# The probabilities of an attention block turned by DMA transposes in place of TensorE transposes

### What is the reference?

```python
# attention: 16 heads of 64, 4 key/value heads, blocks of 128 queries, each sees 256 keys
scores = jnp.einsum('bnqkgd,bnskd->bnkgqs', q, kb) * (HEAD_DIM ** -0.5)
scores = jnp.where(mask, scores + bias, -jnp.inf)
m = jnp.maximum(jnp.max(scores, axis=-1, keepdims=True), sink)
p = jnp.exp(scores - m)
denom = jnp.sum(p, axis=-1, keepdims=True) + jnp.exp(sink - m)
probs = (p / denom).astype(v.dtype)
o = jnp.einsum('bnkgqs,bnskd->bnqkgd', probs, vb)
...
# gated MLP, the bulk of the work
u = h @ w_in                      # 1024 -> 5632
c = conv3(u) + conv_b
y = (c[..., :D_FF] * jax.nn.silu(c[..., D_FF:])) @ w_out
```

### What does the change do?

The steps `t` and `tc` go. SyncE gets a step `tr` for each unit, at slot s+3 of TensorE's list, which waits for GpSimd's scaling and issues one transposing DMA of 128x1024 bf16 from SBUF to SBUF. `pv` waits for two of them. `P`, which the exponential writes, has two buffers where it had four; the scaling writes to a buffer of its own (`Pn`, two of them) and waits for the transposing DMA of two units before; the exponential waits for the scaling of two units before. `PT` has two buffers where it had one.

```diff
-            put(pe, s + 4, ("t", m, 2 * w), ("t", m, 2 * w + 1))
-            put(dve, s + 3.5, ("tc", m, 2 * w), ("tc", m, 2 * w + 1))
+            put(pe, s + 3, ("tr", m, 2 * w), ("tr", m, 2 * w + 1))
...
-        P = [R[:, 12832 + 1032 * i:12832 + 1032 * (i + 1)].rearrange("p (h t) -> p h t", h=4) for i in range(4)]
-        PT = R[:, 16960:19008].rearrange("p (b t) -> p b t", b=4)
+        P = [R[:, 12832 + 1032 * i:12832 + 1032 * (i + 1)].rearrange("p (h t) -> p h t", h=4) for i in range(2)]
+        Pn = [R[:, 14896 + 1024 * i:14896 + 1024 * (i + 1)] for i in range(2)]
+
+        PT = R[:, 16944:21040].rearrange("p (w u h k q) -> p w u h k q", w=2, u=2, h=4, k=2)
...
+                if s[0] == "tr":
+                    _, n, u = s
+                    w_ = u // 2
+                    q.wait_ge(g_nr, count["nr", n, u])
+                    if u % 2 == 0 and (n > NT or w_ > 1):
+                        wait_full(q, ("pv", n, w_ - 2) if w_ > 1 else ("pv", n - 1, w_ + 6))
+                    q.dma_start_transpose(out=PT[:, w_ % 2, u % 2].rearrange("p h k q -> p (h k) q"),
+                                          in_=Pn[u % 2]).then_inc(d_tr[u % 4], 16)
...
-                elif what == "t":
-                    _, n, u = s
-                    need(s)
-                    pe.wait_ge(g_nr, count["nr", n, u])
-                    out = bank(s).bitcast(BF16)
-                    for tb in range(2):
-                        for kb in range(2):
-                            for i_ in range(2):
-                                o = ((tb * 2 + kb) * 2 + i_) * 128
-                                m = pe.transpose(out[:, o:o + 128], P[u % 4][:, 2 * tb + i_, kb * 128:(kb + 1) * 128], ident[:, :])
-                    inc_full(m, s)
...
-                    pe.wait_ge(v_tc, count["tc", n, 2 * w_ + 1])
+                    for u in (2 * w_, 2 * w_ + 1):
+                        pe.wait_ge(*turned(n, u))
...
-                                          PT[:, 2 * tb + kb, :], start=(kb == kbs[0]), stop=(kb == 1))
+                                          PT[:, w_ % 2, :, 2 * tb:2 * tb + 2, kb, :], start=(kb == kbs[0]), stop=(kb == 1))
...
-                    if count[s] > 4:
-                        wait_full(a, ("t",) + (unit_before(n, u, 4)))
+                    if count[s] > 2:
+                        a.wait_ge(g_nr, count[s] - 2)
...
+        def turned(n, u):
+
+            return d_tr[u % 4], 16 * ((16 * (n - NT) + u) // 4 + 1)
...
-                    v.tensor_copy(PT[:, :, 256 * half:256 * half + 256],
-                                  bank(key).bitcast(BF16).rearrange("p (b t) -> p b t", b=4)).then_inc(v_tc, 1)
...
                     g.wait_ge(v_rc, count["rc", n, u])
-                    g.tensor_tensor(out=P[u % 4][:, :, 0:256], in0=P[u % 4][:, :, 0:256],
+                    if n > NT or u > 1:
+                        g.wait_ge(*turned(*unit_before(n, u, 2)))
+                    g.tensor_tensor(out=Pn[u % 2].rearrange("p (h t) -> p h t", h=4), in0=P[u % 2][:, :, 0:256],
```

More of the change, by code:

```diff
@@ L269, in build @@
     for e, names in (("act", ("id", "si", "sq", "rs", "pe", "ek", "eq", "x")),
-                     ("dve", ("tp", "fo", "x1", "x2", "x3", "hp", "ev", "b", "rc", "tc", "eo", "ho")),
+                     ("dve", ("tp", "fo", "x1", "x2", "x3", "hp", "ev", "b", "rc", "eo", "ho")),
                      ("pool", ("mu", "hc", "nr"))):
@@ L342, in build @@
             keys = [s + (0,), s + (1,)]
-        elif s[0] in ("k", "q", "v", "t", "pv", "o", "nm", "pm"):
+        elif s[0] in ("k", "q", "v", "pv", "o", "nm", "pm"):
             keys = [s]
@@ L399, in build @@
         d_cast = [sem(f"d_cast{i}") for i in range(5)]
+        d_tr = [sem(f"d_tr{i}") for i in range(4)]
         d_h = [sem(f"d_h{i}") for i in range(NH)]
@@ L408, in build @@
         v_nm = [sem(f"v_nm{i}") for i in range(2)]
-        v_pl, v_hp, v_ev, v_b, v_rc, v_tc, v_eo, v_ho = (sem(n) for n in (
-            "v_pl", "v_hp", "v_ev", "v_b", "v_rc", "v_tc", "v_eo", "v_ho"))
+        v_pl, v_hp, v_ev, v_b, v_rc, v_eo, v_ho = (sem(n) for n in (
+            "v_pl", "v_hp", "v_ev", "v_b", "v_rc", "v_eo", "v_ho"))
         g_set, g_mu, g_hc, g_h1, g_nr = (sem(n) for n in ("g_set", "g_mu", "g_hc", "g_h1", "g_nr"))
@@ L437, in read_out @@
                 return v_b, 4 * (count["b", key[1], key[2]] - 1) + 2 * key[3] + 2
-            if what == "t":
-                return v_tc, count["tc", key[1], key[2]]
             if what == "pv":
@@ L787, in scalar_program @@
                             a.wait_ge(v_b, 4 * (count["b", n, u] - 1) + hs + 2)
-                        a.activation(out=P[u % 4][:, hs, 0:257], in_=sm[u % 2][:, hs, 0:257], func=AF.Exp,
+                        a.activation(out=P[u % 2][:, hs, 0:257], in_=sm[u % 2][:, hs, 0:257], func=AF.Exp,
                                      bias=negm[:, u % 4, hs:hs + 1], scale=-1.0,
                                      accum_out=den[:, u % 4, hs:hs + 1]).then_inc(a_x, 1)
+        def turned(n, u):
+            return d_tr[u % 4], 16 * ((16 * (n - NT) + u) // 4 + 1)
         def unit_before(n, u, k):
```

### Where does the old version spend its time?

How to read it: one execution, slowest core, us unless ns; L and a number is a source line. 1 busy time by engine, 2 the same in 40 slices (tenths; PEclk the granted TensorE clock), 3 DMA queues, 4 the chain that set the end, 5 groups by cost and what they waited for, 6 DMA issues and landing times.

```text
span 2886.6 us, 43737 instructions; the slowest of 8 cores (2873.7 to 2886.6 us)
## 1 busy us (share of the span) xinstructions
PE 2389.2 (83%) x11582; PEld 1073.5 (37%) x11812; DVE 2026.5 (70%) x4404; ACT 1523.7 (53%) x2801; POOL 1166.0 (40%) x1284
## 2 busy tenths in 40 slices
PE   1199987969787889789888798898898898898997
PEld 0044433424243334334334344343343343343433
DVE  3779559676768686865956957947848758669584
ACT  2355244444444454754845836827737647547452
POOL 2445234343425251451542633623624624525432
PEclk9999998989899999999999999999999998999999
DMA  9045687888877644334334334335235244243352
GB/s 245 3 103 124 149 233 140 204 166 202 173 191 173 180 140 162 142 97 163 138 99 154 130 118 163 106 111 190 85 128 176 80 161 143 90 142 124 129 162 97
DMA packets 64176, 412.37 MB, mean 143 GB/s; under 512 B 7104, under 2 KB 7232, under 8 KB 31296
## 3 DMA queue, kind: packets, MB, share of 16 engines
q1 hardware_dynamic: 57456, 369.19, 39.4%
q0 software_dynamic: 6480, 40.37, 10.2%
HBM read 399.05 MB, written 73.40 MB: 164 GB/s over the span
## 4 chain that ended last, share of the span: by engine, by line
PE 48%; DVE 19%; issue 16%; ACT 7%; DMA 5%; POOL 3%; DVEq 1%; ACTq 0%; POOLq 0%; SPq 0%
PE ps L591 20%; PE ps L601 18%; DVE acc L864 4%; PE ps L629 4%; PE ps L693 4%; DVE acc L858 3%; DMA h<-x 2%; DVE region L968 2%; ACT acc L727 2%; ACT region L788 2%; DMA wslot<-wbf 2%; DVE hn L938 2%; ACT L710 1%; POOL act L1037 1%; DVE region L895 1%
## 5 line engine op out<-in xcount | busy, mean ns | idle before, releaser
L591 PE MATMUL ps<-hn,wslot 128*128 128x512 bf16 x5493 | 1303.3, 392 | 228.0 <-DVE acc L864 185.3
L591 PEld LDWEIGHTS ps<-hn,wslot 128*128 128x128 bf16 x5632 | 553.8, 100 | 935.2 <-issue 355.7
L727 ACT ACTIVATE acc<-ps,par_s 128x512 f32<-128x512 f32 x704 | 522.6, 768 | 345.9 <-PE ps L591 344.2
L1037 POOL TENSOR_TENSOR act<-acc 128x512 bf16<-128x512 f32 x330 | 423.2, 1295 | 576.6 <-ACT acc L733 576.3
L601 PE MATMUL ps<-act,wslot 128*128 128x512 bf16 x2607 | 602.8, 387 | 53.0 <-POOL act L1037 48.1
L858 DVE SCALAR_TENSOR_TENSOR acc<-ps,par_s,acc 128x511 f32<-128x511 f32 x704 | 498.1, 741 | 147.5 <-ACT acc L727 145.8
L748 ACT ACTIVATE sq<-h 128x512 bf16<-128x512 f32 x320 | 198.5, 626 | 596.1 <-DVE h L875 273.1
L864 DVE SCALAR_TENSOR_TENSOR acc<-ps,par_s,acc 128x510 f32<-128x510 f32 x704 | 490.2, 736 | 0.0
L601 PEld LDWEIGHTS ps<-act,wslot 128*128 128x128 bf16 x2640 | 261.7, 99 | 381.5 <-issue 88.3
L875 DVE TENSOR_TENSOR h<-ps,h 128x512 f32<-128x512 f32 x128 | 88.3, 690 | 356.5 <-PE ps L601 356.5
L1092 POOL TENSOR_TENSOR sacc<-sacc,sq 128x512 f32<-128x512 f32 x200 | 239.0, 1195 | 243.3 <-ACT sq L748 237.6
(11 more groups left out here) (65 smaller groups left out, 1577.8 us busy)
## 6 DMA issues: line engine op xcount, KB each, us to landing
wslot<-wbf SPq DMA_DIRECT2D x186, 1024.0 KB, 5.8
wslot<-wbf SPq DMA_DIRECT2D x112, 704.0 KB, 4.2
h<-x SPq DMA_DIRECT2D x8, 2048.0 KB, 22.6
mid<-h SPq DMA_DIRECT2D x32, 512.0 KB, 7.1
h<-mid SPq DMA_DIRECT2D x8, 2048.0 KB, 9.4
out<-h SPq DMA_DIRECT2D x16, 1024.0 KB, 8.5
wbf<-wall POOLq DMA_DIRECT2D x15, 1024.0 KB, 14.1
wslot<-wall POOLq DMA_DIRECT2D x11, 1024.0 KB, 9.0
```

The costliest lines, as they stand in the source:

```text
L591: m = pe.matmul(bank(s + (ag,)), w[:, kc * 512 + sub * 128:kc * 512 + sub * 128 + 128], hn_of(n)[:, kc, :], start=(kc == 0), stop=(kc == K ...
L727: a.activation(out=acc[k % NACC][:, ag, :], in_=bank(key), func=AF.Identity, bias=pc(cb), scale=pc(w2)).then_inc(a_id, 1)
L1037: g.tensor_tensor(out=act_of(n)[:, jj, :], in0=acc[k % NACC][:, 0, :], in1=acc[k % NACC][:, 1, :], op=ALU.mult).then_inc(g_mu, 1)
```

### How long did it take before?

| what | before |
|---|---|
| median of 3 runs | 2913.2 us (2885.25 to 3079.58) |
| profiled execution, its own time | 2887.66 us |
| its span, slowest core | 2886.6 us (cores 2873.7 to 2886.6) |
| PE (TensorE matmul) busy | 2389.2 us, 83% |
| DVE (VectorE) busy | 2026.5 us, 70% |
| ACT (ScalarE) busy | 1523.7 us, 53% |
| POOL (GpSimd) busy | 1166.0 us, 40% |
| HBM read, written | 399.05 MB, 73.40 MB |

### Did it help?

Slower: a run takes 2.9% more time than it did.

The kernel became slower: 1.0287 times the time of the kernel before, 95% interval 1.0243 to 1.0331. The profiled execution took 2968.55 us (before: 2887.66). The medians of all runs, 3041.47 and 2899.47 us, are not compared, as in some runs of both kernels the cores of one die were slowed together; ratios here leave those out.

The account below looks back on a forecast made before the run. VectorE was taken to bound the attention slots most (busy 101 us of 114), with ScalarE and TensorE close behind. The terms -40 + 20 + 30 gave some 10 us up, from 2913 to about 2920 us, range 2860 to 3070.

Parts of the forecast that it names:

- a change within 2%: Whole kernel: time within 2% of the kernel before, chance 0.48, against 0.40 for slower by over 2%.
- the one way named to be clearly slower: Attention slots: each transposing DMA takes 5.8 us, two after a load 17.4 against 9.7; 250 us, a time near 3160.
- the gain: Attention slots: transposes and copies go; half of VectorE's relief counted, 5 us in each of eight passes, 40 us.
- the price of the two buffers: Attention slots: exponential waits for the previous pair's scaling, 1.7 us a pair, mostly covered by ScalarE's slack; 20 us counted.
- the price of late DMAs: Between scaling and product with the values: transposing DMAs land late behind weight loads, 0.5 us a pair on average, 30 us.

### Why was the prediction right and where it missed?

The forecast was 2920 us, within 2860 to 3070; the profiled execution took 2968.55 us, inside the range, and slower by 2.9% where a change within 2% had been held a little more likely than slower. The forecast added 10 us to a time before of 2913, which was itself 25 us above the profiled execution before; the measured change is 81 us (2968.55 less 2887.66). That the time fell inside the range was in part luck: the one way named to be clearly slower was late DMAs, and the time was lost in another place. Of the three terms of the sum, the gain was right in size only where P has four buffers, the price of the two buffers was far too small, and the price of late DMAs was too large.

**The main cause** is the halving of P, the buffers that the exponential writes, from four to two. With two, ScalarE may not start a pair before GpSimd has scaled the pair before. Four buffers put back, with all transposing DMAs kept, brought the ratio from 1.029 to 0.992; two buffers put into the kernel before, with TensorE's transposes kept, brought it to 1.029. ScalarE's wait for the scaling was 174.0 us in the changed kernel, 184.3 us in that second one, and is not among the waits where there are four buffers.

**The step that failed: two buffers priced at 20 us.** The mechanism was seen ahead of time. Its wait was read as 1.7 us a pair, some 109 us over 64 pairs, and most of it was taken to be covered by ScalarE's own slack. The measured price is 0.036 of 2882 us, about 105 us, as the difference between the changed kernel and the same with four buffers (1.0287 less 0.9924); with the DMAs left out of both it is 119 us (1.0273 less 0.9861), and in the kernel before 84 us (2966.39 less 2881.9). So two sizes were wrong. The wait itself was 174.0 us, 2.7 us a pair: the distance of 1.7 us had been read in a trace in which scaling and exponential did not depend on each other, and once they do, there were 42 waits of 4.1 us on average and 8.3 us at most. And the price of 105 us is 60% of that wait, where 20 of 109 us had been counted, less than a fifth: ScalarE's idle time did not cover it.

Why it did not is read from the traces and not tested link by link. GpSimd's list puts the scaling behind a small step of the MLP (the halo step) that waits for VectorE's convolution, the convolution waits for ScalarE, and with two buffers ScalarE waits for the scaling. The three stand in a ring one pair long, so a delay can go round. VectorE's convolution waited 283.7 us for ScalarE in place of 145.8, TensorE's projection 285.3 us for VectorE in place of 185.3. In the one turn followed, the convolution ahead of the halo step was held by something else, VectorE's bias step before it, which had waited 2.34 us for TensorE's scores. The position behind the halo step is not the whole of it either. With the scaling planned a slot earlier the wait fell to 64.8 us, but the ratio only to 1.025; the same earlier scaling with four buffers gave 1.007. In that order two buffers still cost 1.8%, about 52 us, and the order itself 1.4%. How much of the loss each link carries stays open.

**The gain of 40 us** for the transposes and copies taken away was right in size, but only with four buffers. With four buffers and 124 of the 128 DMAs left out the ratio was 0.9861, 40 us of 2881.9. With two buffers it did not show: the changed kernel (1.0287), the same without its DMAs (1.0273) and the kernel before with two buffers, which keeps TensorE's transposes (1.029), all took about the same time. Measured one upon the other, the three parts of the loss are 40 us gained, 119 us for two buffers and 4 us for the DMAs: 83 us, where the sum had 10.

**The late landing, put at 30 us**, cost almost nothing in the changed kernel: 1.0287 with the DMAs and 1.0273 without, which the intervals do not tell apart. The DMAs landed in a median of 4.8 us and 12.2 us at most; the products with the values, which are planned three slots behind the DMAs, never stood for them, and the scaling only 15.3 us. With four buffers the DMAs cost about 18 us. The strongest way to be slower, DMAs landing too late for the products, did not happen.

**The clock.** The mean granted clock of the slowest core was 0.934 of full speed against 0.953, and in the attention stretch 0.90 against 0.93: a mix of the two levels of 1.2 and 2.4 GHz. Two rows of the timeline of the kernel after show both levels:

```profile
2013.60 5.25 PE L599 MATMUL ps<-hn,wslot 128*128 128x512 bf16 x16 [2.73 <-DMA wslot<-wbf]
...
2018.68 3.62 PE L637 MATMUL ps<-hn,wslot 128*128 128x512 bf16 x16
```

TensorE had stood idle 2.73 us before the first; from 2013.60 to 2016.96 the granted clock was 0.50, and the 16 matmuls took 5.25 us. The next 16 of the same size took 3.62 us at a granted clock of 1.00. The lower clock is not the main cause: the kernel before with two buffers lost the same time at a clock of 0.950. But it seems to have taken back some of what the change saved. The two largest groups of matmuls, with equal counts in both traces, were busy 1968.2 us in the changed kernel (1357.0 + 611.2) and 1936.8 us in the kernel before with two buffers (1337.0 + 599.8), 31 us more for the same matmuls. How much of that reached the time was not tried, so it stays beside the ring as a reason why the transposes taken away brought nothing.

On the price of the DMAs themselves: in the changed kernel without 124 of them SyncE's queue took 37.2% of the 16 engines' 2959.9 us, with them 44.0% of 2967.5 us; 204.6 us for 124 DMAs is, as an estimate, 1.65 us of all sixteen engines for 256 KB each, 159 GB/s. The same difference between the two kernels with four buffers (45.5% of 2860.5 us, 38.5% of 2837.4 us) gives 1.7 us. Against the kernel before, whose plain transfers took 39.4% of 2886.6 us, it gives only 1.3 us, 199 GB/s, so the plain transfers' own time varies from run to run. What that queue moved without the 124 was 370.24 MB in 1101 us, 336 GB/s. The Trainium skill's page "Advanced Engine Details and Errata", section "X-Bar Transpose (TRN2)", says that such DMAs are as fast as regular ones, with 350 to 400 GB/s expected; by that, as an estimate, one would take 0.7 us. This case's traces do not agree: 159 to 199 GB/s, about half the rate of the plain DMAs beside them. It decided nothing here: the DMAs cost 4 us with two buffers and 18 us with four.

### What carries over to other kernels?

When a change takes buffers from one stage to make room for another, price the buffers first, by following the new wait to what its releaser itself waits for. If that leads back to the engine that will wait, do not count on the work taken off the engines in that ring: here 40 us of it did not show with two buffers and did with four. The distance between two instructions in a trace in which they are independent says little of the wait once one depends on the other (1.7 us a pair was read, 2.7 us came), and an engine's idle time need not cover a new wait if other engines wait for its results. To tell a change's parts apart, run the suspect part alone on both sides: put into the old kernel and taken out of the new one.

### What did the runs show of the hardware that was not expected?

A transposing DMA of 128x1024 bf16 from SBUF to SBUF took 1056 packets ((192624 - 61680) / 124), about 248 bytes each, where the 369.19 MB of plain transfers on the same queue of the kernel before took 57456 packets, 6.4 KB each. It held SyncE itself for longer than a plain DMA, whose issue takes 0.32 us at the median, as in this line of the kernel after:

```profile
2022.38 0.32 SPq L491 DMA_DIRECT2D wslot<-wbf  x1
```

and for a transposing one (duration in ns, smallest, median, largest):

```profile
L517 SPq DMA_TRANSPOSE region<-region x128: 1231/1244/6835, 1169.8 to 2775.3; - x128
```

So it takes 1.24 us at the median and at most 6.8 us of SyncE. That did not matter here: TensorE waited 27.1 us in all for weight loads, where it waited 27.8 us in the kernel before, and without 124 of these DMAs the ratio was 1.0273 against 1.0287.
